# GLA stage of a hybrid decoder trunk: when the next chunk's keys are transposed, where the norms stand, and tiny activations that ask for tables

**Profile.** One profiled execution on the slowest core, in us unless ns is written; L12 is line 12 of the kernel. 1 busy time (PEld: TensorE's weight loads), 2 busy tenths in 40 slices (PEclk: granted clock), 3 DMA queues, 4 the chain that ended last, 5 costly groups with the idle time before them and its releaser, 6 DMA issues.

```text
span 1557.3 us, 25442 instructions; the slowest of 8 cores (1544.0 to 1557.3 us)
## 1 busy us (share of the span) xinstructions
PE 1353.2 (87%) x7101; PEld 638.9 (41%) x7240; DVE 839.5 (54%) x1170; ACT 827.7 (53%) x1185; POOL 428.1 (27%) x570
## 2 busy tenths in 40 slices
PE   3677788889778888898988888999999999999994
PEld 1233343434333434344444443444444444444441
DVE  5676555544675634025665653455555555555555
ACT  2265777788647578965555532334444443433433
POOL 2214231312132304121111122233333333333322
PEclk9699999999989999999999999999999999999997
DMA  9642221211220105149811105113131323221301
GB/s 185 105 133 69 62 62 61 62 59 28 89 69 7 59 4 111 38 83 176 199 67 43 56 15 181 57 58 112 58 112 59 125 70 115 84 87 59 101 31 55
DMA packets 45828, 124.71 MB, mean 80 GB/s; under 512 B 5743, under 2 KB 21376, under 8 KB 42624
## 3 DMA queue, kind: packets, MB, share of 16 engines
q1 hardware_dynamic: 27872, 98.98, 19.5%
q0 software_dynamic: 17824, 24.10, 9.5%
HBM read 105.08 MB, written 35.78 MB: 90 GB/s over the span
## 4 chain that ended last, share of the span: by engine, by line
PE 71%; ACT 8%; issue 7%; DVE 7%; DMA 3%; POOL 2%; DVEq 0%; ACTq 0%; SPq 0%; POOLq 0%; another core or an unknown queue 0%
PE ps L1228 14%; PE ps L1235 7%; PE ps L1350 7%; PE ps L394 7%; PE ps L412 7%; PE ps L1376 6%; PE ps L839 6%; PE ps L304 6%; PE ps L837 2%; DMA wreg<-w_kr 2%; PE ps L1367 2%; ACT pT L613 1%; PE ps L352 1%; PE ps L1358 1%; DMA hTG<-x 1%
## 5 line engine op out<-in xcount | busy, mean ns | idle before, releaser
L613 ACT ACTIVATE pT<-ps 128x1024 bf16<-128x1024 f32 (+1 forms) x320 | 279.6, 892 | 127.4 <-PE ps L397 60.2
L394 PE MATMUL ps<-qT,kT 96*128 96x512 bf16 (+3 forms) x640 | 188.3, 364 | 24.8 <-ACT pT L613 22.6
L412 PE MATMUL ps<-pT,V 128*128 128x512 bf16 (+3 forms) x613 | 175.2, 360 | 24.8 <-ACT dn L602 12.3
L304 PE MATMUL ps<-hT,wreg 128*128 128x512 bf16 (+1 forms) x622 | 165.1, 401 | 19.6 <-DVE hT L663 9.8
L512 POOL TENSOR_TENSOR dn<-dn,sg 128x512 f32<-128x512 f32 x32 | 39.8, 1244 | 317.9 <-ACT dn L605 301.4
L1228 PE MATMUL ps<-hu,wP 128*128 128x512 bf16 x500 | 120.5, 381 | 2.4 <-ACT sgg L1008 1.7
L839 PE MATMUL ps<-hTG,wreg 128*128 128x512 bf16 x493 | 115.2, 379 | 8.3 <-DVE qt L1058 5.1
L1228 PE MATMUL ps<-wreg,wP 128*128 128x512 bf16 x497 | 119.3, 379 | 0.8
L1376 PE MATMUL ps<-wpg,x1nT 128*128 128x512 bf16 x501 | 114.6, 379 | 3.6 <-ACT x1nT L1526 3.0
L1254 ACT ACTIVATE sa<-ps 128x512 bf16<-128x512 f32 x112 | 66.3, 592 | 91.7 <-DVE t L1261 52.1
L394 PEld LDWEIGHTS ps<-qT,kT 96*128 96x128 bf16 x640 | 64.5, 101 | 103.1 <-issue 60.6
(11 more groups left out here) (191 smaller groups left out, 2449.3 us busy)
## 6 DMA issues: line engine op xcount, KB each, us to landing
xtP<-x SPq DMA_DIRECT2D x28, 512.0 KB, 4.2
out<-xtP SPq DMA_DIRECT2D x28, 512.0 KB, 2.9
xt<-x SPq DMA_DIRECT2D x16, 512.0 KB, 3.6
hTG<-x SPq DMA_DIRECT2D x16, 512.0 KB, 4.2
hu<-hT SPq DMA_DIRECT2D x8, 1024.0 KB, 4.1
hTG<-hu SPq DMA_DIRECT2D x8, 1024.0 KB, 6.9
hu<-hu SPq DMA_DIRECT2D x4, 2048.0 KB, 10.4
wreg<-hu SPq DMA_DIRECT2D x4, 2048.0 KB, 9.9
```

The source lines that it names most:

```text
L304: ins = pe.matmul(ps[o][0:width, :], lhsT=w[:, k, col:col + width], rhs=hT[:, k, :], start=k == 0, stop=k == 7)
L394: ins = pe.matmul(ps[o][:, c0:512], lhsT=kT[0:96, 2 * i + hh, T * 128:(T + 1) * 128], rhs=qT[b % 2][0:96, 2 * i + hh, c0:512], start=True, ...
L412: ins = pe.matmul(ps[4 + hh][:, c0:512], lhsT=V[:, T, i, hh:hh + 2, :].rearrange("p a d -> p (a d)"), rhs=pT[f % 3][:, hh, c0:512], start= ...
L613: act.activation(out=pT[f % 3][:, :, c0:512], in_=big[:, score_bank(f):score_bank(f) + 2, c0:512], func=AF.Exp, scale=SCALE).then_inc(*pro ...
```

**Timings so far.**

- time, median of 3 executions: 1555.17 us (1553.22 to 1557.53)
- profiled execution, its own time: 1558.87 us
- its span, slowest core: 1557.3 us (cores 1544.0 to 1557.3)
- G pass on that core: about 680 to 947 us
- in those 267 us: TensorE busy: 236.02 us, granted clock 1.00
- VectorE / ScalarE / GpSimd busy: 157.26 / 133.63 / 51.41 us
- mean share of the DMA engines from 799 us on: 0.17 and below

**Reference program.**

```python
D_MODEL = 1024; BATCH = 16; SEQ = 2048
GLA_HEADS = 4; GLA_HEAD_K = 64; GLA_HEAD_V = 128; GLA_GATE_NORMALIZER = 16.0

def step(state, inp):                       # one chunk of one sequence
    qi, ki, vi, bi = inp                    # bi: running sum of the log gates
    o_inter = jnp.einsum('bhcd,bhde->bhce', qi * jnp.exp(bi), state)
    decay = jnp.exp(jnp.where(causal, bi[..., :, None, :] - bi[..., None, :, :], -jnp.inf))
    attn = jnp.einsum('bhid,bhjd,bhijd->bhij', qi, ki, decay)
    o = o_inter + jnp.einsum('bhij,bhje->bhie', attn, vi)
    b_last = bi[:, :, -1:, :]
    k_dec = ki * jnp.exp(b_last - bi)
    state = state * jnp.exp(b_last[:, :, 0, :])[..., None] + jnp.einsum('bhcd,bhce->bhde', k_dec, vi)
    return state, o

h = rmsnorm(x, norm_in_g); proj = h @ w_in  # split into all branches
o_mla = causal attention, 8 heads; y_a = (o_mla * silu(gate_mla)) @ w_mla_br
log_a = log_sigmoid(gk_low @ w_gk_up + b_gk) / 16
o_gla = rmsnorm(gla_chunked(qg, kg, vg, log_a), gla_norm_g)
y_b = (o_gla * silu(gate_gla)) @ w_gla_br
x = x + (sigmoid(merge_a) * y_a + sigmoid(merge_b) * y_b) @ w_out
x = x + sigmoid(rmsnorm(x) @ w_ple_gate) * rmsnorm(p @ w_ple)
return rmsnorm(x, final_norm_g)
```

**Modification.**

`turn_k(n + 1)` now stands right behind the state update of chunk n for chunks up to 28, and `evac_k(n + 1)` behind VectorE's state update and sum of chunk n. The chunks 29 to 31 keep the old place. VectorE's `norm(n)` moves behind the copies of the window's last projection. ScalarE gets a Silu of one column ahead of the window's first gate projection and an Exp of one column behind the last gate projection; their results are read by nothing.

```diff
+                warm = sb(st_, "warm", [128, 16], F32)
+                def turned_early(n):
+                    return n <= 28
 # tensor
-                            for w in todo[:-2]:
+                            for w in todo[:-1]:
                                 unit(u, w)
-                            if u:
+                            if n >= 0 and not turned_early(n):
                                 turn_k(n)
-                            if todo:
-                                unit(u, todo[-2])
                             if u:
                                 outputs(n)
                                 if n + 1 < 32:
                                     scores(n + 1)
                                 states(n)
+                                if turned_early(n + 1):
+                                    turn_k(n + 1)
                                 if u == 8:
                                     opening(pe, t, 1)
                                 if n:
...
                             if n == -1:
                                 last(pe, "M_den_ln", "M_o_cp")
                                 scores(0)
+                                turn_k(0)
 # scalar
+                            if todo and t == 2:
+                                act.activation(out=warm[:, 2 * u:2 * u + 1], in_=gc[:, 0:1], func=AF.Silu)
                             for w in todo[-1:]:
                                 after(u, w)
+                            if u < 7 and t == 3:
+                                act.activation(out=warm[:, 2 * u + 1:2 * u + 2], in_=gc[:, 0:1], func=AF.Exp)
 # vector
-                            for w in todo[:-2]:
+                            for w in todo[:-1]:
                                 after(u, w)
                             if u == 8:
                                 opening(dve, 0, t, 0)
-                            if u:
+                            if n >= 0 and not turned_early(n):
                                 evac_k(n)
-                            for w in todo[-2:-1]:
-                                after(u, w)
                             if u:
                                 state(n)
                                 total(n)
+                                if turned_early(n + 1):
+                                    evac_k(n + 1)
                                 if n and u < 8:
                                     finish(n - 1)
+                            for w in todo[-1:]:
+                                after(u, w)
+                            if u:
                                 norm(n)
                                 if u == 8:
                                     opening(dve, 0, t, 1)
                                     finish(n - 1)
-                            for w in todo[-1:]:
-                                after(u, w)
+                            if n == -1:
+                                evac_k(0)
```

**Predicted.** TensorE was taken to bound the G pass, working 236 of 267 us, with only short waits to close. Gains of 6 + 7.4 + 1, about 14.5 us off 1555.2, gave 1541 us, 8 times in 10 between 1535 and 1547.

**Effect.** Change in run time: -1.2%.

The changed kernel takes 1537.56 us, the median of five executions, where the kernel before takes 1555.17 us. The ratio is 0.9879 with an interval of 0.9865 to 0.9893, 18.8 us (16.6 to 21.0). The profiled execution took 1535.18 us.

What follows compares the result with a forecast made beforehand.

Steps and rivals of the forecast that it cites:

- Window 0: G pass, state update's wait for transposed keys: about 0.85 us won seven times, 6 us; the next key copy takes the rest.
- The head of window 0: G pass, start of window 0: small waits on Silu and Exp were said to stay.
- Windows 2 and 3: G pass, waits for the second query projection's copy and a Silu behind its table load: 5.1 and 2.3 us, both go.
- Norm and bank order: Window 2: banks free much earlier and the norm no longer ahead of the query copy end its 5.1 us of waits.
- The tiny activations: G pass: the tiny Exp brings nothing and puts an estimated 0.2 us into window 0's chain.
- 6 + 7.4 + 1: Gains in us: window 0's key wait, waits of windows 2 and 3, one key wait outside the seven units.
- The way to a slower end: Keys' copy stops a projection in every window by about 0.3 us, 28 waits: about 1560 us; slower at all 0.02.

**Why the prediction was right, and where its sizes were off.**

The prediction was 1541 us, within 1535 to 1547; measured were 1537.6 us against 1555.2 us before.

**Main cause.** TensorE had four recurring stops in each unit of the G pass. The profile shows them as 1.5 us for the transposed keys, which VectorE copied only after its two scans (window 0); 0.6 to 0.85 us at the second key projection, for the copy of the second query projection (window 2); 0.33 us at the second gate projection, for a Silu behind its table load; and 0.21 us at the second value projection, for the Exp of the forget gate (window 0). Transposing the keys a chunk ahead removes the first and changes the order in which projections and transposes take the three PSUM banks, so that no projection stops for the other three. That the bank order does this is read from the code and from the wait rows that went; no run changed it alone. With the early transposes alone (norms back, no tiny activations) the G pass's stretch of projections fell from 224.5 to 211.0 us. Moving the norms on top gave 3.9 us more (207.1), and the tiny activations took 1.3 back (208.4). Another 1.2 us came off behind the pass.

**Window 0: the size right, partly by luck.** It was said that of the 1.5 us key wait only 0.85 us is won, as the fourth value projection takes the bank of the new transpose and stops for its copy behind scan, state update and sum. That projection does wait, 0.60 us by the profile, and from the outputs of window 0 to those of window 1 the gain is 0.82 us. It starts 1.43 us behind the scan, where 1.65 were foreseen. Still, two things are missing in that account. One is that this wait alone doesn't set the pace: copying the keys ahead of the sum removed it and left the stretch at 208.4 us, since scan, sum, root, norm and mask let the next outputs begin 4.87 us behind the scan either way. The other is the wait at the head of the window, which is the next step, and with it the place where the tiny Exp is paid: its 0.2 us were charged to this term, but the distance from window 0 to window 1 is 7.12 us with it and without. That 0.82 stands beside 0.85 is therefore partly luck.

**The head of window 0: a step that failed.** The small waits on Silu and Exp there were said to stay. The one on Exp went. The second value projection had waited for the bank of the second forget-gate projection, which the second Exp frees; without the key transpose in between it takes the bank that the first Exp frees. From the outputs of window 3 to those of window 0 it took 8.01 us before and 7.63 with the early transposes alone, 0.38 us a unit; the tiny activations took 0.23 of that back.

**Windows 2 and 3: the waits right, their size too small.** The prediction took 7.4 us straight from the wait rows. The step that failed is that a wait row's time is the time lost. From start to start the two windows gained 0.85 and 0.48 us a unit, 9.2 us in seven. How the row falls short is seen in one unit of the kernel before (timeline, 797 to 829 us):

```profile
802.01 0.28 PE L859 MATMUL ps<-ident,kt 128*128 128x128 bf16 x2
802.12 1.89 PE L839 MATMUL ps<-hTG,wreg 128*128 128x512 bf16 x8
...
808.41 0.28 PE L859 MATMUL ps<-ident,kt 128*128 128x128 bf16 x2
809.54 1.89 PE L839 MATMUL ps<-hTG,wreg 128*128 128x512 bf16 x8 [0.85 <-DVE qt L1058]
...
815.83 0.28 PE L859 MATMUL ps<-ident,kt 128*128 128x128 bf16 x2
816.44 1.89 PE L839 MATMUL ps<-hTG,wreg 128*128 128x512 bf16 x8 [0.33 <-ACT sgg L1008]
...
821.32 0.60 ACT L1008 ACTIVATE sgg<-ps 128x512 bf16<-128x512 f32 x1 [0.56 <-PE ps L839]
821.93 1.28 ACT L984 ACT_TABLE_LOAD   x1
823.23 1.09 ACT L984 ACTIVATE soft<-ps 128x512 f32<-128x512 f32 x2
823.97 0.27 PE L859 MATMUL ps<-ident,kt 128*128 128x128 bf16 x2
824.46 1.89 PE L837 MATMUL ps<-wreg,hTG 128*128 128x512 bf16 x8 [0.22 <-ACT soft L984]
```

A transpose pair in front of a projection lets it start 0.11 us later when nothing is waited for (802.01 to 802.12 us). With the wait it was 1.13 us (808.41 to 809.54), so 1.02 us was lost where the row says 0.85; in window 3 it was 0.61 us (815.83 to 816.44), so 0.50 us where the row says 0.33; and at the second value projection 0.49 us, so 0.38 where the row says 0.22. The idle time is counted from the end that the profile gives to the transposes, 0.28 us after their start, and that is 0.17 us too late each time. The Trainium skill says so of TensorE on the page "Perfetto Trace Analysis", section "Tensor Engine Instruction (MATMUL, LD_WEIGHTS)": the end time is an estimate from the instruction's size and not observed. This trace agrees, with 0.28 us shown for a pair that holds the next work up by 0.11 us.

**Norm and bank order: two reasons given for one stop.** The prediction gave both for the end of the second key projection's wait, without asking whether one would do. Either ends the wait, but they don't give the same time back. Moving the norm alone, with the keys in their old place, brought 6.3 us (218.3 us): window 1 to 2 fell from 7.30 to 6.41 us. With the early transposes alone it fell only to 7.03. In the kernel before, the second query projection's copy started 2.0 us behind that projection, because the norm ahead of it waited 1.07 us for GpSimd. With the early transposes that delay no longer reaches a projection. It reaches the mask instead, and the outputs of window 2 stop 0.3 to 0.6 us for it. So the moved norm is still worth 3.9 us there. Both together brought 17.4 us (207.1 us), 2.4 us less than 6.3 and 13.5.

**The tiny activations: rightly no gain, cost told wrongly.** The prediction had the tiny Exp cost 0.2 us a unit. It costs 0.5 us in all, 0.07 a unit: it is shown as 0.20 us long, but the next Exp starts 0.11 us after it. The tiny Silu, to which it gave no cost, takes 0.8 us: in every second unit the last Silu starts 0.26 us later, and a projection waits 0.51 us for its bank instead of 0.23. Why isn't known. With the keys in their old place the same two instructions had gained 1.6 us (218.3 to 216.7), since there the first Silu's table load was still waited for. The load takes 1.28 us. The Trainium skill, page "ScalarE: Activation LUTs", section "What ACT_TABLE_LOAD costs", has about 1283 ns for it and about 1380 ns of drain besides. The first agrees; the second isn't seen here, where in the lines above the last Silu ends at 821.92 us, the load starts at 821.93 and the first Exp at 823.23.

**The sum.** Foreseen were 6 + 7.4 + 1, about 14.5 us. The stretches show 16.1 us in the pass and 1.2 behind it, 17.3 us: 5.7 in window 0, 9.2 in windows 2 and 3, 0.9 at the head of window 0, 0.2 at the ends of the pass and 1.2 behind it. The ratio of the totals says 18.8 us, with an interval that holds 17.3. Of the 2.8 us between 14.5 and 17.3, 1.8 lie in the waits of windows 2 and 3 and 0.9 in the wait for the Exp, which was put at nothing.

**The way to a slower end.** The strongest one named, a stop of 0.3 us for the key copy in every window, came true once in a unit, not four times: in the other windows no scan stands ahead of the copy. In window 2 of the changed kernel it ends at 802.23 us, and the next user of its bank is the second projection behind the transposes, which comes at 802.60. Its price was also added up wrongly: 28 waits of 0.3 us are 8.4 us, and taken from the 14.5 us, which already pay for the tiny Exp, they end near 1549 us and not at 1560.

**What to carry to other kernels.**

A transpose that a later step needs should be placed where its copy stands behind nothing long on the copying engine, and then the ring of banks has to be walked through: each move shifts who waits for whose copy. What a stop costs is read from start to start of the work around it, not from the idle time in a wait row. Once the stops of a loop are short, measure each part of a change alone: a part that helped before the main fix (here the early table requests, 1.6 us) can cost after it (1.3 us). And a wait that ends isn't yet time won: moving the keys alone ended the wait for the second query projection's copy and won 0.3 of the 0.85 us, as the same delay then stopped the next step.

**What the runs showed of the hardware.**

TensorE's granted clock falls to half for a few matmuls on some cores and not on others, at the same place in the program. At the head of the P pass TensorE waits 2.35 us for VectorE in the kernel before. In the profiled execution of the kernel before, cores 1, 2 and 7 show a lower clock right behind that and again at the next pause of 2.26 us. They took 76.8 us from the last G projection to the first gate matmul, the other five 73.5 us: 3.3 us for two such falls. Core 1 of the kernel before, and core 1 of the changed kernel behind the same wait (busy times of TensorE, its weight loads, VectorE, ScalarE and GpSimd, then granted clock, DMA share, GB/s):

```profile
945.00:948.00 3.00, 3.00 (x9) 1.08 (x8) 0.00 (x0) 0.60 (x1) 0.00 (x0) 0.50 0.43 175
```

```profile
928.00:931.00 3.00, 3.00 (x15) 1.36 (x14) 0.69 (x1) 0.60 (x1) 0.00 (x0) 1.00 0.57 175
```

Nine matmuls instead of fifteen in 3 us at a granted clock of 0.50, the 1.2 GHz level. The changed kernel has the same wait, 2.36 us, and no core's clock fell there in the profiled execution. The kernel with the keys copied ahead of the sum has both falls on one core, at 75.7 instead of 72.3 us. The old kernel with only the norm moved has one fall on all eight cores, at 75.2 instead of 73.5 us. Such falls make 1.7 or 3.3 us of difference between executions, more than most steps studied here. They are 3.3 of the 23.7 us between the two profiled spans, and another 2.5 us of the 23.7 lie ahead of the first G projections, where the change touches nothing. That the ratio shows 18.8 us and the stretches 17.3 can be such chance; it wasn't tested.
